# One transformer kernel: the delta rule's preparation issued inside the levels of the tile before, and several stages joined

### What does this kernel compute?

```python
def gdn_chunk(s, q, k, v, g, beta):
    c = q.shape[2]
    gcum = jnp.cumsum(g, axis=-1)
    incl = jnp.tril(jnp.ones((c, c), dtype=bool))
    strict = jnp.tril(jnp.ones((c, c), dtype=bool), -1)
    decay = jnp.exp(jnp.where(incl, gcum[..., :, None] - gcum[..., None, :], -jnp.inf))
    kk = jnp.einsum('bhid,bhjd->bhij', k, k)
    a_mat = jnp.where(strict, beta[..., :, None] * kk * decay, 0.0) + jnp.eye(c, dtype=q.dtype)
    rhs = jnp.concatenate([v * beta[..., None], k * (beta * jnp.exp(gcum))[..., None]], axis=-1)
    sol = lax.linalg.triangular_solve(a_mat, rhs, left_side=True, lower=True, unit_diagonal=True)
    u, w = sol[..., :DV_A], sol[..., DV_A:]
    v_new = u - jnp.einsum('bhck,bhkv->bhcv', w, s)
    qk = jnp.einsum('bhid,bhjd->bhij', q, k) * decay
    o = jnp.einsum('bhck,bhkv->bhcv', q * jnp.exp(gcum)[..., None], s) + jnp.einsum('bhij,bhjv->bhiv', qk, v_new)
    g_last = gcum[..., -1:]
    s_new = s * jnp.exp(g_last)[..., None] + jnp.einsum('bhck,bhcv->bhkv', k * jnp.exp(g_last - gcum)[..., None], v_new)
    return s_new, o
```

### What was edited?

- Opening: the blocks that load x and that project are one. Each of the eight feature tiles of x goes from the turn to its square, its scaling by the norm's weight and its high and low parts; the first weight block multiplies a tile as soon as it is there. The factor 1/rms of a token is applied when a product leaves PSUM, now by VectorE. The masks come as bytes.
- Delta rule: the preparation has parts 0 to 5 (part 6 on VectorE sets `X`); those of tile t+1 are issued in levels 0 to 6 of tile t. `NAT`, `QKT`, `XT`, `qg`, `kbg`, `kdec`, `vbeta` and `elast` exist twice, in the weights' buffers that are idle there. Its PSUM results all go through bank pair 1.
- Sample step: its state and the page table are loaded during the delta rule; the first eight gathers of index keys are issued in it. The group norm takes one root and one reciprocal on 8 partitions in place of four on 128, and spreads the result with a matmul.
- The turning of keys and values to rows is issued between the steps of the index scores, in one block.
- In layer 1 the first group of latent gathers is issued one block earlier.

The diff, cut:

```diff
+            xrow = qkvT[:, :, :].rearrange("p a n -> p (a n)")[:, 0:NT * D].rearrange("p (t n) -> p t n", t=NT)
+            vrow = gateT[:, 0, 0:P]
+            to_in = Scaled(NORM1, hn_hi, hn_lo)
+            EARLY = 4
...
+                    sp.dma_start(consts[:, 0:2 * P], d["consts"][:, 0:2 * P]).then_inc(id_in, 16)
+                    sp.dma_start(xrow[0:META, 0, :], meta).then_inc(x_in, 16)
...
+                    load_weights(sp, 4)
+                    sp.dma_start(consts[:, 2 * P:], d["consts"][:, 2 * P:]).then_inc(const_in, 16)
+                    load_weights(sp, NRAW)
...
+                    for k in range(KT):
+                        act.wait_ge(x_out, k + 1)
+                        to_in.act_tile(act, k)
+                        if k == 3:
+                            split_high(act, 0)
+                    split_high(act, 1)
+                    split_high(act, 2)
+                    act.wait_ge(eps_set, 1)
+                    to_in.act_root(act)
...
+                    for k in range(KT):
+                        dve.wait_ge(xt_ready, k + 1)
+                        nc.vector.tensor_copy(hT[:, k], PS[2 + k % 2][:, :TOK]).then_inc(x_out, 1)
+                        dve.wait_ge(x_out, k + 1)
+                        if k:
+                            to_in.dve_tile(dve, k - 1)
+                        if k == 3:
+                            split_low(dve, 0)
+                    to_in.dve_tile(dve, KT - 1)
+                    split_low(dve, 1)
+                    split_low(dve, 2)
+                    to_in.dve_inverse(dve)
...
+                        dst = xr[:, n % 2, 3:] if n < JAB else project_to(n)
+                        nc.vector.tensor_tensor(halves(dst), job_psum(n), halves(token_rstd), ALU.mult).then_inc(psum_free[n % 2], 1)
...
+                    def tile_ready(k):
+                        if k + EARLY < KT:
+                            turn_rows(k + EARLY)
+                        pe.wait_ge(lo_ready, to_in.t0 + k + 1)
...
-                        multiply(pe, n, hn_hi, hn_lo)
+                        multiply(pe, n, hn_hi, hn_lo, tile_ready if n == 0 else None)
+                        if n == 0:
+                            to_in.pe_sums(pe)
...
+            NAT0, QKT0, X, XT0, T1, EI = (work[:, i] for i in range(6))
+
+            def spare(i, n):
+                return w_flat[:, 512 * i:512 * i + 512 * n]
+            NATS, QKTS, XTS = ((a, spare(2 * i, 2).rearrange("p (s n) -> p s n", s=8)) for i, a in enumerate((NAT0, QKT0, XT0)))
...
+            kbgs = (kbg0, spare(7, 1).rearrange("p (h v) -> p h v", h=8))
+            kdecs, vbetas = ((a, raw[:, 5, 4 * i:4 * i + 4].rearrange("p k (a v) -> p (k a) v", a=2))
+                             for i, a in enumerate((kdec0, vbeta0)))
...
+                    column_factors(0)
+                    decays(0)
+                    for t in range(NT):
+                        n, c0 = rows_of(t), P * t
+                        for l in range(levels(t)):
+                            for g in range(2 if l else 0):
                                 s = 2 * (steps_before(t) + l) + g
                                 act.wait_ge(g_t1, s + 1)
                                 nc.scalar.activation(T1[:n, 4 * g:4 * g + 4, :n], ps8(0, n)[:, 4 * g:4 * g + 4], ACT.Copy)\
                                     .then_inc(g_t1c, 1)
+                            if t + 1 < NT and l == 0:
+                                column_factors(t + 1)
+                            if t + 1 < NT and l == 2:
+                                decays(t + 1)
...
+                    def prepare(t, part):
                         n, c0 = rows_of(t), P * t
 
                         def bcv(c):
                             return c.unsqueeze(2).to_broadcast([n, 8, DH])
+                        if part == 0:
+                            link(dve, nc.vector.tensor_copy(XTS[t % 2][:n, :, :n], eye(n)))
+                        elif part == 1:
+                            dve.wait_ge(g_gps, t + 1)
+                            dve.wait_ge(g_cols, 3 * t + 3)
+                            link(dve, nc.vector.tensor_tensor(sl4(EI, n), ps8(1, n).rearrange("p (b a) n -> p b a n", b=2),
+                                                              bch(cols[:n, 0:8], n), ALU.subtract))
+                            nc.vector.tensor_scalar(EI[:n, :, :n], EI[:n, :, :n], 0.0, None, ALU.min).then_inc(g_d, 1)
+                            nc.vector.tensor_tensor(ccol[:n, 2], cols[:n, 16:24], cols[:n, 0:8], ALU.subtract).then_inc(g_d, 1)
+                        elif part == 2:
+                            dve.wait_ge(g_bps, t + 1)
+                            bp, ep = (PS[1][:, 512 * i:512 * i + 512].rearrange("p (a n) -> p a n", a=4)[:, :, :n] for i in range(2))
+                            nc.vector.scalar_tensor_tensor(kb[:, :, :n], qkvT[:, 4:8, c0:c0 + n], -1.0, bp,
+                                                           ALU.mult, ALU.mult).then_inc(g_kb, 1)
+                            nc.vector.tensor_tensor(qgs[t % 2][:, :, :n], qkvT[:, 0:4, c0:c0 + n], ep, ALU.mult).then_inc(g_kb, 1)
+                            link(dve, nc.vector.tensor_tensor(ccol[:n, 1], ccol[:n, 0], cols[:n, 8:16], ALU.mult))
+                        elif part == 3:
+                            dve.wait_ge(g_tps, t + 1)
+                            dve.wait_ge(g_e, 2 * t + 2)
+                            ktok, vtok = (PS[1][:n, 512 * i:512 * i + 512].rearrange("p (h v) -> p h v", h=8) for i in range(2))
+                            nc.vector.tensor_tensor(kbgs[t % 2][:n], ktok, bcv(ccol[:n, 1]), ALU.mult).then_inc(g_tok, 1)
+                            nc.vector.tensor_tensor(kdecs[t % 2][:n], ktok, bcv(ccol[:n, 2]), ALU.mult).then_inc(g_tok, 1)
+                            nc.vector.tensor_tensor(vbetas[t % 2][:n], vtok, bcv(cols[:n, 8:16]), ALU.mult).then_inc(g_tok, 1)
+                            link(dve, nc.vector.tensor_tensor(
+                                EI[:n, :, :n], EI[:n, :, :n],
+                                cst["incl"][:n, :n].unsqueeze(1).to_broadcast([n, 8, n]), ALU.mult))
+                        elif part in (4, 5):
+                            dve.wait_ge(g_kk, 2 * t + part - 3)
+                            dst = (NATS, QKTS)[part - 4][t % 2]
+                            nc.vector.tensor_tensor(dst[:n, :, :n], ps8(1, n), EI[:n, :, :n], ALU.mult).then_inc(g_nat, 1)
+                            dve.wait_ge(g_nat, 2 * t + part - 3)
+                        else:
+                            nc.vector.tensor_copy(X[:n, :, :n], eye(n)).then_inc(g_init, 1)
+                            dve.wait_ge(g_init, t + 1)
+
+                    for part in range(7):
+                        prepare(0, part)
+                    for t in range(NT):
+                        n = rows_of(t)
+                        NAT, XT = NATS[t % 2], XTS[t % 2]
...
+                            if t + 1 < NT:
+                                prepare(t + 1, l)
...
+                    def prepare(t, part):
+                        n, c0 = rows_of(t), P * t
+                        end = c0 + n
+                        ident = cst["ident"]
+                        if part == 0:
+                            if t >= 2:
+                                pe.wait_ge(g_tile, t - 1)
+                            nc.tensor.transpose(PS[1][:n, 0:8], rows[:, 0, c0:end], ident[:8, :8])
+                            nc.tensor.transpose(PS[1][:n, 8:16], rows[:, 1, c0:end], ident[:8, :8])
+                            nc.tensor.matmul(PS[1][:, 16:24], rows[:, 0, end - 1:end].to_broadcast([8, P]), ident[:8, :8],
+                                             start=True, stop=True)
+                            for a in range(4):
+                                mm = nc.tensor.matmul(PS[1][:, 24 + a:25 + a], sel_h[0:8, 8 + a, :], rows[:, 0, end - 1:end],
+                                                      start=True, stop=True)
+                            mm.then_inc(g_cps, 1)
+                        elif part == 1:
+                            pe.wait_ge(g_cols, 3 * t + 1)
+                            for h in range(H):
+                                mm = nc.tensor.matmul(PS[1][:n, slot(h) * P:slot(h) * P + n], sel_h[0:8, h, :n], rows[:, 0, c0:end],
+                                                      start=True, stop=True)
+                            mm.then_inc(g_gps, 1)
+                        elif part == 2:
+                            pe.wait_ge(g_d, 2 * t + 1)
+                            for i, r in ((0, 1), (1, 2)):
+                                for a in range(4):
+                                    mm = nc.tensor.matmul(PS[1][:, 512 * i + P * a:512 * i + P * a + n], sel_h[0:8, 8 + a, :],
+                                                          rows[:, r, c0:end], start=True, stop=True)
+                            mm.then_inc(g_bps, 1)
+                        elif part == 3:
```

(118 more changed lines are left out.)

535 lines of the change are left out of this document (234 added, 301 removed).

### What does the profiler show before the change?

The page is one execution under the profiler, slowest core; times in us unless marked ns, Lnnn a source line. Parts: engine busy times, 40 slices in busy tenths (PEclk is TensorE's granted clock), DMA queues, the critical chain, the costliest instruction groups (busy, mean ns, idle before and its releaser), DMA issues. The chain is left out here.

```text
span 2522.5 us, 36519 instructions
## 1 busy us (share of the span) xinstructions
PE 2044.2 (81%) x15454; PEld 1763.6 (70%) x15454; DVE 1102.0 (44%) x1775; ACT 642.1 (25%) x1117; POOL 270.4 (11%) x258
## 2 busy tenths in 40 slices
PE   4999678788448766446999999977668779999998
PEld 3999477777224433225999999963346559999998
DVE  2622243343537655653535435452323336443443
ACT  3422311111113222102312213232323333222223
POOL 0000000000016100031201001100022212110111
PEclk8999687887556556557999999988879989999999
DMA  5331220000133210032232333300034552323320
GB/s 161 75 90 31 29 25 1 1 1 1 36 104 91 60 35 0 0 104 74 84 92 84 91 88 88 84 11 1 0 150 168 209 159 76 93 85 90 91 84 35
DMA packets 236918, 175.42 MB, mean 70 GB/s; under 512 B 36156, under 2 KB 222289, under 8 KB 232564
## 3 DMA queue, kind: packets, MB, share of 16 engines
q1 hardware_dynamic: 224468, 117.98, 17.8%
q0 software_dynamic: 11776, 54.54, 6.1%
q10 hardware_dynamic: 544, 1.03, 0.1%
HBM read 163.97 MB, written 9.65 MB: 69 GB/s over the span
## 5 line engine op out<-in xcount | busy, mean ns | idle before, releaser
L278 ACT ACTIVATE w_hi<-raw 128x1024 fp32r<-128x1024 f32 (+1 forms) x192 | 198.7, 1036 | 671.9 <-PE ps L304 671.9
L283 DVE TENSOR_TENSOR w_lo<-raw,w_hi 128x1024 fp32r<-128x1024 f32 (+1 forms) x192 | 274.6, 1431 | 150.5 <-ACT w_hi L278 150.3
L304 PE MATMUL ps<-x_hi,w_hi 128*128 128x268 f32 x1280 | 265.8, 289 | 20.8 <-DVE w_lo L283 20.8
L304 PE MATMUL ps<-x_lo,w_hi 128*128 128x268 f32 x1280 | 263.9, 288 | 0.0
L304 PE MATMUL ps<-x_hi,w_lo 128*128 128x268 f32 x1280 | 263.5, 288 | 0.0
L304 PE MATMUL ps<-xn_hi,w_hi 128*128 128x268 f32 x1168 | 240.9, 288 | 2.6 <-PEq L2022 1.9
L304 PE MATMUL ps<-xn_lo,w_hi 128*128 128x268 f32 x1168 | 239.4, 286 | 0.0
L304 PE MATMUL ps<-xn_hi,w_lo 128*128 128x268 f32 x1168 | 239.0, 286 | 0.0
L304 PEld LDWEIGHTS ps<-x_hi,w_hi 128*128 128x128 f32 x1280 | 201.5, 190 | 21.0 <-issue 21.0
L304 PEld LDWEIGHTS ps<-x_lo,w_hi 128*128 128x128 f32 x1280 | 202.1, 190 | 0.0
L304 PEld LDWEIGHTS ps<-x_hi,w_lo 128*128 128x128 f32 x1280 | 200.9, 190 | 0.0
(11 more groups left out here) (545 smaller groups left out, 3293.5 us busy)
## 6 DMA issues: line engine op xcount, KB each, us to landing
raw<-in_w_up SPq DMA_DIRECT2D x64, 512.0 KB, 4.1
raw<-in_w_down SPq DMA_DIRECT2D x64, 512.0 KB, 4.2
raw<-in_w_in_ab SPq DMA_DIRECT2D x32, 512.0 KB, 3.9
raw<-in_w_out_ab SPq DMA_DIRECT2D x8, 512.0 KB, 7.2
raw<-in_w_out_c SPq DMA_DIRECT2D x8, 512.0 KB, 7.5
bias_rows<-oT SPq DMA_DIRECT2D x1, 3136.0 KB
band<-bias_rows SPq DMA_DIRECT2D x8, 320.0 KB, 6.4
raw<-in_w_in_c SPq DMA_DIRECT2D x5, 512.0 KB, 3.9
```

The costliest lines, as they stand in the source:

```text
L278: nc.scalar.activation(w_hi[:, n % NSPLIT, :nk], raw[:, n % NRAW, :nk], ACT.Copy).then_inc(hi_done, 1)
L283: nc.vector.tensor_tensor(w_lo[:, n % NSPLIT, :nk], raw[:, n % NRAW, :nk], w_hi[:, n % NSPLIT, :nk].bitcast(F32), ALU.subtract).then_inc(s ...
L304: mm = nc.tensor.matmul(PS[n % 2][:, 512 * s:512 * s + HALF], w, x[:, k, s * HALF:(s + 1) * HALF], start=a, stop=b)
```

### What were the times without the change?

| | before |
|---|---|
| timed, median of 3 | 2526.86 us (2523.2 to 2527.08) |
| the profiled execution's own time | 2524.31 us |
| its span in the profile | 2522.5 us |
| TensorE matmul busy | 2044.2 us (81%) |
| VectorE busy | 1102.0 us (44%) |
| ScalarE busy | 642.1 us (25%) |
| GpSimd busy | 270.4 us (11%) |
| mean granted TensorE clock | 0.846 |

### What was expected?

The prediction took the change to act where engines wait for each other, not where TensorE is full. Savings of 48 + 28 + 13 + 25 + 7 = 121 us off 2527 gave 2406 us, range 2372 to 2442.

### Did it help?

The edit saved 5.2% of the run time.

| | before | after |
|---|---|---|
| timed, median | 2524.24 us (2520.39 to 2527.84, 8 runs) | 2392.69 us (2384.51 to 2400.46, 8 runs) |
| the profiled execution's own time | 2524.31 us | 2391.11 us |
| its span in the profile | 2522.5 us | 2389.3 us |
| TensorE matmul busy | 2044.2 us | 1998.0 us |
| VectorE busy | 1102.0 us | 1113.2 us |

The ratio after to before is 0.9479, 95% interval 0.9459 to 0.9498. The forecast was 2406 us, 121 us less than before; measured are 131.6 us less.

The account below looks back on a forecast made before the run.

Parts of the forecast that it names:

- Delta rule: Delta rule's tiles: preparation hidden inside the levels ahead saves 75 us, stretching the levels costs 25; net 48 us less.
- The way to the other side: Delta rule's levels: parts queued in order on TensorE stall 28 levels by 5 us, ending near 2545 us; slower given 0.03.
- Opening: Kernel's start: with tiles flowing one by one, the first product starts near 25 us, not 57.2; 28 us less.
- Turns and index: Stage behind the group norm: turns between index steps start index work some 30 us earlier, part given back; 25 us less.
- Sample step and group norm: The 66 us stretch with VectorE busy 43: state loaded ahead and one reciprocal for four; 13 us less.
- Earlier latents: Layer 1, first group of latent gathers issued one block earlier: perhaps 7 us less.

### Why was the prediction right?

The time came out 13 us below the forecast of 2406 and inside its range. The kernel went from 2524.2 to 2392.7 us. The main causes are two. The delta rule, which works on one tile of tokens after another, lost 54.0 us, because a tile's preparation now runs inside the levels of the tile ahead. The stage that turns keys and values and scores the index lost 51.5 us in the profile, above all because index work no longer waits behind the turns and a block border: its first pick comes 35.3 us earlier. Two terms of the forecast were far off and one was missing, and their errors cancelled in part; that the sum came so near is partly luck.

- **Delta rule, forecast 48 us less, measured 54.0 less.** The mechanism held, and nearly the size (75 us hidden less 25 of stretch make 50, so the 48 was 2 short of its own terms). In tile 1 the 21.3 us without a level went, and the levels grew by 5.7 us, where 6 to 7 were forecast. With the same buffers, but the preparation issued behind the join, the stage took 304.6 us, as long as before (303.0), and the kernel 2455.9 us. In kernels with the changed delta rule the stage varied between 242.4 and 249.0 us.
- **The way to the other side: each level stalls by 5 us on parts that wait in order, 2545 us.** It didn't come. The seven levels of tile 1 grew by 5.7 us together, 0.8 each.
- **Opening, forecast 28 less, measured 29.4.** The first product starts at 23.4 us in place of 57.2. That tiles flow one by one, which the forecast named as the reason, matters little for it: with all eight awaited the product starts at 29.4, the projection ends 4.2 us later, and the time shows no loss. The other 25 us are left to the norm's factor, now applied behind the product, and to the joined blocks; no run parts these two.
- **Turns and index, forecast 25 less, measured 51.5: this is the term that was mis-sized.** It said that index work starts some 30 us earlier and that a part is given back as TensorE work. The first mask operation came 36.8 us earlier and the first pick 35.3, and nothing was given back. The 35.3 us can be told apart. With the turns ahead of the scores in the same block the first pick came 22.7 us later and the kernel took 2423.3 us: this is the interleaving. A block border between turns and scores put 4.8 us on top, with TensorE standing still for 5.6. The last 7.8 us, to the kernel before, are a longer border (TensorE stood still for 10.6 us, 5.0 more, while SyncE issued all stores of the turned rows behind the last turn, 7.6 us) and a page table that was loaded only behind it. Then the stage's end: VectorE no longer waits 2.86 us for TensorE there nor works out page indices for 1.7 us, together 4.6. That leaves 11.7 us between the first and the last pick, at a mean granted clock of 0.69 in place of 0.58 from the first pick on. They are not safely the change's: of three more kernels with the same code in this stage one had 0.71, but two had 0.62 and 0.60, and these took 7.1 and 9.8 us longer there. Over these four the stage's loss is 42 to 53 us, so the forecast was too small in each. Undoing the early gathers of keys alone gave 2402.9 us, which doesn't part from the changed kernel.
- **Sample step and group norm, forecast 13 less, measured 7.4.** VectorE's work fell from 43 to 35 us, but the stretch stayed a chain, as VectorE's timeline after shows:

```profile
604.42 3.49 DVE L1189 RECIPROCAL work<-work 8x536 f32<-8x536 f32 x1 [4.60 <-ACT work L1139]
610.23 0.71 DVE L1193 TENSOR_TENSOR oT<-oT,ps 128x536 f32<-128x536 f32 x1 [2.31 <-PE ps L1125]
```

  The one reciprocal waits 4.6 us for ScalarE's root, and the products behind it wait for the matmuls that spread the factors, up to 2.3 us each. On 8 partitions it takes 3.49 us, as long as each of the four on 128 before (3.50). The page indices moved into this stretch as well.
- **Earlier latents, forecast 7, measured 7.5.** No run isolates them.
- **Missing: layer 1's MLP loop, 15.6 us more.** No step of the forecast looked at code the diff doesn't touch. It is due to where the loop lies in TensorE's instruction stream. A pass takes 103.1 and 102.5 us in place of 95.0, because TensorE stands still for 5.98 and 5.45 us behind the loop's two jumps back and has less than the full clock beside them; 18 packets of instructions more are loaded. Twelve small matmuls ahead of it, 48 instructions, took both standstills away: 1638.7 us in place of 1655.9 from the bit search behind the index stage to the end, and a median of 2377.4 us. A block border added for another purpose, two recorded instructions on TensorE, did the same. Of eight profiled kernels, the three with 98 packets have no such standstill, the five with 116 packets have both.

The forecast's sum of 121 us less thus lies near the measured 131.6 because 26 us too little for the index stage and 6 for the delta rule stand against 15.6 us that were not foreseen and 6 us too much for the sample step.

### What carries over to other kernels?

Work that stands alone in a chain is worth nearly its whole length when it is issued into the gaps of the chain ahead: 21 us hidden for 6 us of stretch, although TensorE had looked 90% busy there. Price a join by when the bounding engine's first operation can start, not only by the work moved, and learn how far the stage behind it varies with the clock before all of its gain is put down to the change: here by 11 us between kernels with the same code in it. With a rolled loop in a kernel, compare the count of instruction packets and the idle time at the loop's head after every change ahead of it; two instructions were enough here to give or take 15 us.

### What did the runs show of the hardware?

- **A loop's place in the instruction stream costs or gives 15.6 to 17.3 us in its two repeated passes.** The same loop of TensorE, 1,578 recorded instructions in a pass, repeats without any load of instructions in three kernels and loads nine 16 KB packets at each jump back in five. The standstills last 5.45 to 6.33 us; a pass takes 102.5 to 104.3 us with one and 95.0 without. Two instructions more ahead of the loop were enough to end them (its first jump back is the 26,654th recorded instruction in place of the 26,652nd); so were 48, and in the kernel before, which has none, it stood 25 later. The same loop in layer 0 shows no standstill in any of the eight. The Trainium skill, "Runtime: NRT & Kernel Launch", section "Instruction fetch mechanics", says that instructions are loaded in 16 KiB blocks of 256, and that a taken branch whose target isn't in the current window of two pages has to wait until its page is loaded. The trace agrees with the first and with a load behind the jump: the packets have 16 KB, and two of them begin in each standstill. It doesn't agree with the window of two pages: the loop is over six times 256 instructions long, and in three kernels it jumps back twice without any load. Here the measurement decides. Which places are bad, and why, no run here shows.
- **TensorE keeps the low clock through long full stretches.** In the changed kernel's index stage it was busy 40.00 of 40.00 us at a granted clock of 0.50, the 1.2 GHz level, behind 50 us at 0.81 with 43.5 busy. With the turns ahead it was busy 50.00 of 50.00 us at 0.50. In the delta rule's levels it had 1.00 with 17.9 of 20 us busy. The four profiles with the same code in this stage took 115.4, 116.9, 124.0 and 126.8 us for it, at a mean granted clock of 0.69, 0.68, 0.61 and 0.59. Whole executions of the changed kernel go the same way, from 2384.51 us at 0.877 to 2400.46 us at 0.865. What sets the clock in this stage no run here shows.
